# Banded attention in three steps, normalised before its transposes, and another order of the engines between rotary products and keys

### What is the reference?

```python
def _layer(x, ...):
    h = _rmsnorm(x, g_pre)
    proj = h @ w_in
    (a_b, a_c, a_h, a_g, b_ql, b_kvl, b_kr, b_g, c_va, c_vb, c_g,
     d_q, d_k, d_v, d_g) = jnp.split(proj, _split_points(), axis=-1)
    ya = _short_conv_mixer(a_b, a_c, a_h, conv_a_w, conv_a_b) * jax.nn.silu(a_g)
    yb = _mla_mixer(b_ql, b_kvl, b_kr, ...) * jax.nn.silu(b_g)         # latent attention, full
    yc = _conformer_conv_mixer(c_va, c_vb, ...) * jax.nn.silu(c_g)     # 31 taps, LayerNorm, swish, pointwise
    yd = _windowed_gqa(d_q, d_k, d_v, swa_sink, rel_bias) * jax.nn.silu(d_g)   # band of +-128 keys
    out = jnp.concatenate([ya, yb, yc, yd], axis=-1) @ w_out
    return x + _rmsnorm(out, g_post)
# _windowed_gqa, for a block of 128 queries and its 256 or 384 keys:
#   e = exp(sc - m); p = e / (sum(e) + exp(sink - m)); o = p @ v
```

### What does the change do?

Three things change together. First, a banded unit now takes three chunks: scores in one, transposes at the head of the next, the product with the values at the head of the one after; on TensorE the three stand together ahead of the chunk's own matmuls. Second, the probabilities are normalised before the transposes, by GpSimd (a sum, a power of -1, a product over 256 or 384 columns and two heads); the 128x128 reciprocal on DVE, its transpose on TensorE and the product at the end are gone, the transposes' third block of keys lies in other banks, and the sums of the latents' squares move to another bank. ACT and DVE take the parts of a unit in another order, and the first convolution tap of a chunk stands ahead of the evacuation. Third, in the passage the order of all engines is new: the values go to the banks of the banded units and come in two halves, keys and queries of heads 0 and 1 come before those of heads 2 and 3, head 1 is copied out and split later by GpSimd, and both pointwise products come within the first steps of full attention, one after the other in the same banks.

```diff
--- before.py
+++ after.py
@@ -56,7 +56,7 @@
 C = {name: n for n, name in enumerate(CHUNKS)}
 NC = len(CHUNKS)
 
-LATER = ["rope", "rope_sw", "bv0", "bv1", "bk1", "bqn1", "bk0", "bqn0"]
+LATER = ["rope", "rope_sw", "bk0", "bqn0", "bk1", "bqn1"]
 for _n, _name in enumerate(LATER):
     C[_name] = NC + _n
 
@@ -88,7 +88,7 @@
 
 NB = HEADS * NT
 
-HEAD_AT = {NT + 2: 2, NT + 3: 2, 2 * NT + 2: 3, 2 * NT + 3: 3}
+HEAD_AT = {2: 1, 3: 1, NT + 2: 2, NT + 3: 2, 2 * NT + 2: 3, 2 * NT + 3: 3}
 
 B_SQ = ("ah1",)
 
...
@@ -640,8 +644,9 @@
                         k0, nk, b0 = keys(n)
                         if u >= 1:
                             pe.wait_ge(*got("dm_ok", u))
-                            if CHUNKS[u + D_AT - 1] in B_SQ:
-                                pe.wait_ge(*got("bstat_ok", 1))
+                            if u >= 2:
+
+                                pe.wait_ge(*got("dpt_lo", u - 1))
                         else:
                             pe.wait_ge(*got("dst_lo", HEADS))
                             pe.wait_ge(*got("kd_lo", 4))
@@ -655,26 +660,30 @@
                     def d_transpose(u):
                         n, kv = DU[u]
                         _, nk, _ = keys(n)
-                        pe.wait_ge(*got("de_ok", u + 1))
+                        pe.wait_ge(*got("dn_ok", u + 1))
                         if u >= 1:
-                            pe.wait_ge(*got("do_ok", u))
+                            pe.wait_ge(*got("dpt_lo", u))
                         else:
                             pe.wait_ge(*got("vd_lo", 1))
+                        if u == NU - 1:
+                            pe.wait_ge(*got("dm_ok", NU))
                         for b in range(nk):
                             for g in range(2):
-                                last = tr(bank67[:, (2 * b + g) * P:(2 * b + g + 1) * P],
-                                          Pd[:, g, b * P:(b + 1) * P], ident[:, :])
+                                dst = ps[:, 6, (2 * b + g) * P:(2 * b + g + 1) * P] if b < 2 else ps[:, 4 + g, 384:512]
+                                last = tr(dst, Pd[:, g, b * P:(b + 1) * P], ident[:, :])
                         last.then_inc(q["dt_mm"], 1)
 
                     def d_out(u):
                         n, kv = DU[u]
                         k0, nk, _ = keys(n)
-                        pe.wait_ge(*got("dr_ok", u + 1))
                         pe.wait_ge(*got("dpt_lo", u + 1))
-                        tr(ps[:, 6, 0:P], drx[:, :], ident[:, :])
+                        if u >= 1:
+                            pe.wait_ge(*got("do_ok", u))
+                        if CHUNKS[u + D_AT + 1] in B_SQ:
+                            pe.wait_ge(*got("bstat_ok", 1))
                         for b in range(nk):
                             for part in range(2):
-                                last = mm(ps[:, 7, 256:512], Vd[:, k0 + b, kv, :, :],
+                                last = mm(ps[:, 7, 0:256], Vd[:, k0 + b, kv, :, :],
                                           PTd[:, part, b * 2 * P:(b + 1) * 2 * P],
                                           start=(b == 0 and part == 0), stop=(b == nk - 1 and part == 1))
                         last.then_inc(q["do_mm"], 1)
@@ -687,15 +696,13 @@
                             continue
                         if 0 <= u < NU:
                             d_scores(u)
-                        project(name, halves, range(0, 1))
+                        if 2 <= u <= NU + 1:
+                            d_out(u - 2)
                         if 1 <= u <= NU:
-                            d_out(u - 1)
-                        project(name, halves, range(1, 2))
-                        project(name, halves, range(2, 5))
+                            d_transpose(u - 1)
+                        project(name, halves, range(0, 5))
                         if name == "cvb0":
                             v_transposes()
-                        if 0 <= u < NU:
-                            d_transpose(u)
                         if name == "dg1":
 
                             pe.wait_ge(*got("msum_ok", 1))
@@ -712,9 +719,9 @@
                         project(name, halves, range(5, 7))
                         if name in B_SQ:
                             pe.wait_ge(*got("bsum_ok", 2))
-                            pe.wait_ge(*got("dm_ok", u + 1))
+                            pe.wait_ge(*got("do_ok", u - 1))
                             for n in range(NT):
-                                last = mm(ps[:, 5, 384 + 2 * n:384 + 2 * n + 2], sqA[:, n * P:(n + 1) * P], pick[:, :],
+                                last = mm(ps[:, 7, 256 + 2 * n:256 + 2 * n + 2], sqA[:, n * P:(n + 1) * P], pick[:, :],
                                           start=True, stop=True)
                             last.then_inc(q["st_b"], 1)
                         project(name, halves, range(7, KD))
@@ -737,40 +744,48 @@
                                           start=((a, b) == (0, 0)), stop=((a, b) == (1, 0)))
                         last.then_inc(q["ch_done"], 1)
 
+                    def v_up(half):
+
+                        pe.wait_ge(*(got("y_ok", 2) if half else got("do_ok", NU)))
+                        for i in range(NT // 2):
+                            t0 = (half * NT // 2 + i) * P
+                            for a, b in three:
+                                last = mm((bank67, bank45)[half][:, i * GW:(i + 1) * GW],
+                                          kvR[:, a, t0:t0 + P], wup[:, b, 2, GW:2 * GW],
+                                          start=((a, b) == (0, 0)), stop=((a, b) == (1, 0)))
+                        last.then_inc(q["v_mm"], 1)
+
                     pe.wait_ge(*got("wlo", POS["w_q"] + 1 - PRE))
                     pe.wait_ge(*got("lat_lo", 2))
                     q_up("rope", GW)
                     q_up("rope_sw", GW + P)
                     pe.wait_ge(*got("wlo", POS["w_kv"] + 1 - PRE))
                     pe.wait_ge(*got("lat_lo", 3))
-                    for name, t0 in (("bv0", 0), ("bv1", NT // 2)):
-                        wait_pair(C[name])
-                        for i in range(NT // 2):
-                            for a, b in three:
-                                last = mm(chunk_ps(name)[:, i * GW:(i + 1) * GW],
-                                          kvR[:, a, (t0 + i) * P:(t0 + i + 1) * P], wup[:, b, 2, GW:2 * GW],
-                                          start=((a, b) == (0, 0)), stop=((a, b) == (1, 0)))
-                        last.then_inc(q["ch_done"], 1)
-                    k_up("bk1", P)
-                    q_up("bqn1", P)
+                    v_up(0)
                     k_up("bk0", 0)
                     q_up("bqn0", 0)
 
+                    pe.wait_ge(*got("k1_raw", 1))
+                    k_up("bk1", P)
+                    v_up(1)
+                    pe.wait_ge(*got("q1_raw", 1))
+                    q_up("bqn1", P)
+
                     def pointwise(m):
-                        dst = (bank67, bank45)[m]
+                        dst = bank67
                         if m == 0:
-                            pe.wait_ge(*got("clo_ok", 2))
-                            pe.wait_ge(*got("do_ok", NU))
+                            pe.wait_ge(*got("vb_lo", NT // 2))
+                            pe.wait_ge(*got("chi_ok", 2))
                         else:
-                            pe.wait_ge(*got("y_ok", 2))
-                        for j in range(2):
-                            for a, b in three:
-                                z = (cHi, cLo)[b]
-                                for h in range(2):
-                                    last = mm(dst[:, h * HALF:(h + 1) * HALF], wpR[:, a, j, m * P:(m + 1) * P],
-                                              z[:, j, h * HALF:(h + 1) * HALF],
-                                              start=(j == 0 and (a, b) == (0, 0)),
-                                              stop=(j == 1 and (a, b) == (1, 0)))
+                            pe.wait_ge(*got("pw_ok", 1))
+                        for a, b, j in ((0, 0, 0), (1, 0, 0), (0, 0, 1), (1, 0, 1), (0, 1, 0), (0, 1, 1)):
+                            z = (cHi, cLo)[b]
+                            if m == 0 and b:
+                                pe.wait_ge(*got("clo_ok", j + 1))
+                            for h in range(2):
+                                last = mm(dst[:, h * HALF:(h + 1) * HALF], wpR[:, a, j, m * P:(m + 1) * P],
+                                          z[:, j, h * HALF:(h + 1) * HALF],
+                                          start=((a, b, j) == (0, 0, 0)), stop=((b, j) == (1, 1)))
                         last.then_inc(q["pw_mm"], 1)
 
                     def b_scores(u):
@@ -784,7 +799,7 @@
                                 pe.wait_ge(*got("ko_ok", 1))
                                 pe.wait_ge(*got("zero_ok", 2))
                         if u < 2:
-                            pe.wait_ge(*free_at(("bk0", "bqn0")[u]))
```

(220 more changed lines are left out.)

15 lines of the change are left out of this document (10 added, 5 removed).

### Where does the old version spend its time?

One profiled execution on the slowest core, in us unless ns is written; L12 is line 12 of the kernel. 1 busy time (PEld: TensorE's weight loads), 2 busy tenths in 40 slices (PEclk: granted clock), 3 DMA queues, 4 the chain that ended last, 5 costly groups with the idle time before them and its releaser, 6 DMA issues.

```text
span 2186.2 us, 28612 instructions
## 1 busy us (share of the span) xinstructions
PE 2149.8 (98%) x11170; PEld 1812.6 (83%) x11170; DVE 1578.5 (72%) x1930; ACT 979.7 (45%) x1731; POOL 612.7 (28%) x344
## 2 busy tenths in 40 slices
PE   8999999999999999999999999999999999999998
PEld 7888887888888888788888888878888888887887
DVE  5499887865449988786455998788654699878853
ACT  4333425863333333586342343268533334337841
POOL 2122333441122223353011222325311222333520
PEclk9999999999999999999999999999999999999999
DMA  5111121033211112104311111201521111120122
GB/s 185 39 39 44 39 82 49 20 133 135 68 39 45 48 49 73 39 21 169 107 58 49 39 44 59 73 30 32 178 96 58 39 41 52 58 63 30 40 73 97
DMA packets 61860, 143.72 MB, mean 66 GB/s; under 512 B 25856, under 2 KB 26368, under 8 KB 61728
## 3 DMA queue, kind: packets, MB, share of 16 engines
q1 hardware_dynamic: 61728, 141.90, 19.8%
HBM read 123.97 MB, written 17.91 MB: 65 GB/s over the span
## 4 chain that ended last, share of the span: by engine, by line
PE 89%; DVE 4%; ACT 3%; DMA 1%; issue 1%; POOL 1%; SPq 0%; DVEq 0%; ACTq 0%
PE ps L572 48%; PE ps L845 15%; PE ps L793 6%; PE ps L808 4%; PE ps L829 4%; PE ps L651 2%; PE ps L677 2%; PE ps L665 2%; DVE accC L1486 2%; PE ps L293 1%; PE ps L770 1%; DMA reciprocal_sums<-brc 1%; PE ps L726 1%; ACT PTb L1268 1%; ACT Pb L1260 1%
## 5 line engine op out<-in xcount | busy, mean ns | idle before, releaser
L572 PE MATMUL ps<-hT,stat 128*128 128x512 f32 x4416 | 1051.7, 392 | 0.8 <-DVE Qst L1405 0.8
L572 PEld LDWEIGHTS ps<-hT,stat 128*128 128x128 f32 x4416 | 817.6, 188 | 164.4 <-issue 2.9
L921 POOL TENSOR_TENSOR stat<-raw,stat 128x1024 fp32r<-128x1024 f32 x92 | 245.1, 2664 | 824.0 <-ACT stat L1093 824.0
L1486 DVE SCALAR_TENSOR_TENSOR accC<-uC,parT,accC 128x1024 f32<-128x1024 f32 x240 | 424.6, 1806 | 2.6
L845 PE MATMUL ps<-woR,catR 128*128 128x512 f32 x1488 | 342.5, 390 | 0.0
L845 PEld LDWEIGHTS ps<-woR,catR 128*128 128x128 f32 x1488 | 277.9, 188 | 56.9
L1667 DVE TENSOR_REDUCE bnb<-ps 128x1 f32<-128x1024 f32 x128 | 156.7, 1224 | 63.2 <-PE ps L793 62.4
L1405 DVE TENSOR_TENSOR PTb<-ps,PTb 128x512 fp32r<-128x512 f32 x256 | 163.8, 681 | 17.5 <-ACT PTb L1268 16.6
L1268 ACT ACTIVATE PTb<-ps 128x512 fp32r<-128x512 f32 x256 | 139.0, 595 | 78.4 <-PE ps L808 76.3
L829 PE MATMUL ps<-PTb,Vb 128*128 128x256 f32 x1024 | 151.4, 292 | 0.0
L1260 ACT ACTIVATE Pb<-ps,bnb 128x1024 f32<-128x1024 f32 x128 | 143.4, 1120 | 14.9 <-DVE bnb L1667 14.7
(11 more groups left out here) (207 smaller groups left out, 2820.6 us busy)
## 6 DMA issues: line engine op xcount, KB each, us to landing
raw<-w_in SPq DMA_DIRECT2D x100, 512.0 KB, 3.6
y<-xs SPq DMA_DIRECT2D x31, 512.0 KB, 2.7
raw<-w_out SPq DMA_DIRECT2D x24, 512.0 KB, 3.6
xs<-x SPq DMA_DIRECT2D x16, 512.0 KB, 3.6
xs<-y SPq DMA_DIRECT2D x16, 512.0 KB, 3.6
xd<-x SPq DMA_DIRECT2D x8, 512.0 KB, 10.0
ropeT<-rope SPq DMA_DIRECT2D x4, 1024.0 KB, 6.0
rbc<-latent_factors SPq DMA_DIRECT2D x8, 512.0 KB, 5.2
```

The source lines that it names most:

```text
L572: last = mm(ps[:, 2 * (c % 2) + h, cols], w[:, a, k, :], hT[:, h, b, k, cols], start=(k == 0 and (a, b) == (0, 0)), stop=(k == KD - 1 and ...
L921: pool.tensor_tensor(dst[:, 1], src, dst[:, 0].bitcast(F32), ALU.subtract).then_inc(q["wlo"], 1)
L1486: last_tap[j] = conv.add(stt(accC[:, j, :], uC[:, j, t:t + T], w, accC[:, j, :], ALU.mult, ALU.add))
```

### How long did it take before?

| what | value |
|---|---|
| time, median of 3 runs | 2188.6 us (2188.33 to 2188.67) |
| profiled execution: its own time / span | 2188.0 us / 2186.2 us |
| granted TensorE clock over the span | 0.999 |
| busy PE / DVE / ACT / POOL | 2149.8 / 1578.5 / 979.7 / 612.7 us |
| chain that ended last: PE, DVE, ACT, POOL | 89%, 4%, 3%, 1% |
| DVE busy in 650 to 700 us (banded units of the second pass) | 46.94 of 50 us |

### Faster or slower?

New time over old: 1.0038, so close to no change.

The changed kernel takes 2196.4 us (2195.6 to 2198.8) against 2188.5 us: a ratio of 1.0038 (95% interval 1.0027 to 1.0048), slower by 7.9 us. The profiled execution took 2197.1 us, with a span of 2195.3 us against 2186.2 us. Its mean granted clock is 0.995, against 0.999.

A forecast was written before the change was run, and what follows sets the result against it. The prediction took TensorE to bound the kernel, busy 2149.8 of 2186.2 us. It summed savings of 7 (transposes), 1.5 (reciprocal waits) and 2 us (passage), about 10 us, to 2178.5 us, between 2167 and 2198 us.

The forecast's parts named there:

- The passage: In the passage TensorE idles 5.1 us ahead of keys, 2.4 us ahead of values, over four passes; 2 us saved.
- The transposes and the waits for reciprocals: In the banded units, 64 reciprocal transposes at 0.11 us go, saving 7 us; TensorE's reciprocal waits go, saving 1.5 us.
- The forecast's way to the other side: In banded chunks of 13 us, 0.4 us wait ahead of 64 transposes loses 26 us, ending near 2204 us; slower 0.20.
- GpSimd's cost of 3 us a unit: In banded units, GpSimd's normalisation adds about 3 us a unit, worked out from its 2.39 us for 1024 columns.

The follow-up runs named there:

- the two kernels with only the passage mended: Changed kernel with GpSimd's rotary-key low part after DVE's rotary-query split: 2189.7 us; that plus DVE's bk0 split and ACT's bk0 copy before the second gate's work: 2182.1 us.

### Why was the prediction wrong?

The main cause is a new wait on the critical path and the granted clock that fell behind it. In the passage, from the first rotary product to the first product of full attention with the values, TensorE waits 3.6 us a pass until DVE has split the first keys, and behind that wait its clock falls from 2.4 to 1.2 GHz. The passage takes 35.4 us instead of 33.6 to 33.9 us, 6.9 us more in four passes. At the column sums, 16 matmuls of one column each near the end of the chunks, the clock falls in two passes more, at 1.6 us each, 3.2 us. With the first keys split earlier (GpSimd kept from working beside DVE's split of the rotary query, a gate put behind the keys) and the sums added earlier, the rest of the change kept, the kernel took 2177.1 us against 2187.5 us, with full clock in all passes. With TensorE only held back at the same place in the old order, idle for 4.1 to 4.4 us, the clock fell in all four passes and the kernel took 2203.8 us.

- *The passage.* The prediction counted 2 us saved of the 7.5 us that TensorE idled there. This step failed. The prediction saw that the new order ties the next keys to the split of the first ones, but gave that tie no length. It is 3.6 us a pass, 14.3 us in all: DVE first splits the rotary query (2.52 us, as GpSimd now works beside it, 1.23 us before), then does a gate (1.21 us), then the keys (1.21 us). Even at full clock nothing is saved: with the passage changed alone, the passes whose clock stayed up took 33.9 us, against 33.6 to 33.9 us before.
- *The clock.* The sum had no term for it; the prediction took the 0.999 of before as given. This failed too. In the kernel with the passage changed alone, the same wait of 3.57 us stands in passes of 33.9 and 35.4 us, so one fall costs 1.5 us. Six falls, four here and two at the column sums, make some 9.2 us by these prices, as much as the span grew (9.1 us). The Trainium skill, "TensorE: Matmul & The Clock Gate", section "Part 1: The HAM clock gate", says that the gate on the array's clock has two states, 1.2 and 2.4 GHz, and that how busy the engine was of late sets which. The trace agrees on the two states: in stretches of half a microsecond the granted clock is 1.00 or 0.50, but for those in which it changes.
- *The transposes and the waits for reciprocals.* The prediction counted 7 + 1.5 us saved, and these were: a chunk fell from 13.17 to 13.00 us, more than the 0.11 us of the transpose. But GpSimd's normalisation took 9.1 us back in eight waits ahead of transposes, and the stretch of the banded units gained only 3.5 us. With the banded units changed alone the kernel took 2186.3 us against 2187.3 us, which is no clear gain.
- *The forecast's way to the other side* was evacuation, split, maximum, exponential and normalisation in one chunk, with 0.4 us of wait ahead of each of the 64 transposes and 26 us lost. The wait exists, but at 8 of them. The larger part of the loss came from the place that the sum had booked as a saving, so the measured 2196.4 us lies inside the stated range (2167 to 2198 us) mostly for reasons that the prediction did not give.
- *GpSimd's cost of 3 us a unit* was sized from an operation on 1024 columns. It is 4.3 us (1.02 + 1.56 + 1.68): the two operations on two columns cost 2.6 us, more than the product.

From the 10.5 us that the sum saved to the 9.1 us by which the span grew are 19.6 us. By an estimate from the figures above, 9.2 us of them are the six falls of the clock, 5.0 us the banded units (3.5 us gained, not 8.5), 2.9 us the passage at full clock (0.9 us lost, not 2 gained) and 2.5 us the rest.

Why the column sums come 0.2 us later with the new banded units was not tried by itself. By the order of the engines, DVE combines the last unit ahead of the evacuation of dg0, the fourth chunk from the end. That the small wait there brings the low clock is borne out by counts: with it, the clock fell in 7 of 16 profiled passes (the change whole, the banded units alone, and the two kernels with only the passage mended); without it, in 0 of 16. Of the 1.6 us that no stretch named so far holds, 1.2 us lie in the first pass's full attention. There TensorE waits once, 1.12 us, for an exponential of ACT, which came late because ACT had waited 1.88 us for a load of output weights; why that load was late is not shown.

### What carries over to other kernels?

When an order of engines is changed, follow the one chain that refills TensorE at each new tie through every engine's queue, and add up what stands ahead of it there: here a gate that nobody waited for, and an operation slowed by a neighbour. Price a wait of TensorE by its idle time and by the clock behind it: look at the granted clock in short stretches, as a mean of 0.995 hid six falls that cost as much as the whole loss. Mend the order before giving up the idea: a few moves of existing instructions turned 0.38% slower into 0.48% faster.

### What did the runs show of the hardware?

- The clock's fall is not certain for a given wait: behind 3.57 us it fell in 6 of 8 profiled passes, behind 2.27 us in 3 of 4, behind 4.1 to 4.4 us in 4 of 4, and behind 1.1 us in 0 of 8.
- It can fall behind work that counts as busy: 16 matmuls of one column (1.95 us), with 0.18 us of wait ahead of them, stood ahead of it in 7 of 16 passes. Without that wait the same matmuls stood ahead of no fall in 16 passes.
- On GpSimd a sum of two columns took 1.02 us in the mean and a power of two columns 1.56 us, beside 1.68 us for a product over 512 or 768 columns.
